# Own-token rounds in 32-column quarters, and another order ahead of the first product, in an eight-core decoder layer

**Trace summary.** The page is one execution under the profiler, slowest core; times in us unless marked ns, Lnnn a source line. Parts: engine busy times, 40 slices in busy tenths (PEclk is TensorE's granted clock), DMA queues, the critical chain, the costliest instruction groups (busy, mean ns, idle before and its releaser), DMA issues.

```text
span 364.9 us, 6160 instructions; the slowest of 8 cores (363.7 to 364.9 us)
## 1 busy us (share of the span) xinstructions
PE 354.9 (97%) x2491; PEld 213.0 (58%) x2491; DVE 177.9 (49%) x372; ACT 148.7 (41%) x256; POOL 43.3 (12%) x79
## 2 busy tenths in 40 slices
PE   7799999999999999999999999999999999999994
PEld 4588557467685787886486767753343544345431
DVE  2854725306859466047437486654431254235701
ACT  3563611037474661275265563745011431223211
POOL 1001004006041130005013050300000000000000
PEclk9999999999999999999999999999999999999998
DMA  7999899393453714062792709899999999999961
GB/s 207 323 305 296 309 295 327 108 317 110 151 196 115 232 52 181 0 155 101 244 322 67 251 31 291 286 294 330 285 341 340 348 360 333 338 341 322 348 221 29
DMA packets 14053, 86.67 MB, mean 238 GB/s; under 512 B 1719, under 2 KB 2759, under 8 KB 4040
## 3 DMA queue, kind: packets, MB, share of 16 engines
q1 hardware_dynamic: 13474, 86.00, 71.6%
q10 hardware_dynamic: 550, 0.27, 0.3%
HBM read 85.73 MB, written 0.26 MB: 236 GB/s over the span
## 4 chain that ended last, share of the span: by engine, by line
PE 95%; DMA 2%; DVE 1%; ACT 0%; SPq 0%; issue 0%
PE bank L1262 26%; PE bank L1272 13%; PE bank L1340 9%; PE bank L1344 8%; PE bank L1341 8%; PE bank L1598 5%; PE bank L1247 4%; PE bank L1252 4%; PE bank L1248 4%; DMA w_raw<-weights_dram 2%; PE bank L1413 2%; PE bank L1390 1%; PE bank L1352 1%; PE bank L1392 1%; PE bank L1391 1%; PE bank L1580 1%
## 5 line engine op out<-in xcount | busy, mean ns | idle before, releaser
L1340 PE MATMUL bank<-h_hi,w_hi 128*128 128x512 f32 x128 | 52.1, 407 | 0.0
L1341 PE MATMUL bank<-h_lo,w_hi 128*128 128x512 f32 x128 | 50.4, 394 | 0.0
L1262 PE MATMUL bank<-w_raw,g_f 128*64 128x512 f32 x160 | 36.5, 598 | 0.0
L1262 PE MATMUL bank<-w_raw,h_own 128*64 128x512 f32 x160 | 36.5, 598 | 0.0
L877 DVE TENSOR_TENSOR w_lo<-w_raw,w_hi 128x2048 fp32r<-128x2048 f32 x12 | 27.3, 2285 | 13.1 <-ACT w_hi L595 13.1
L1344 PE MATMUL bank<-h_hi,w_lo 128*128 128x512 f32 x128 | 32.4, 395 | 0.0
L981 DVE TENSOR_SCALAR f_t<-k_t,hc 128x512 f32<-128x512 f32 x8 | 3.9, 486 | 51.5 <-ACT k_t L745 51.5
L1247 PE MATMUL bank<-w_hi,h_hi 128*128 128x512 f32 x64 | 26.8, 419 | 2.1 <-DVE h_lo L937 2.1
L1340 PEld LDWEIGHTS bank<-h_hi,w_hi 128*128 128x128 f32 x128 | 24.1, 188 | 8.1 <-issue 2.9
L1344 PEld LDWEIGHTS bank<-h_hi,w_lo 128*128 128x128 f32 x128 | 24.1, 188 | 5.7
L568 POOL TENSOR_TENSOR k_t<-k_t,f_t 128x445 f32<-128x445 f32 x8 | 8.1, 1008 | 162.0 <-DVE f_t L986 162.0
(11 more groups left out here) (222 smaller groups left out, 532.0 us busy)
## 6 DMA issues: line engine op xcount, KB each, us to landing
w_raw<-weights_dram SPq DMA_DIRECT2D x77, 1024.0 KB, 13.5
x_in<-x_dram SPq DMA_DIRECT2D x4, 512.0 KB, 11.5
lru_w<-lru_w_dram SPq DMA_DIRECT2D x1, 1024.0 KB, 20.9
v_own<-v_tm ACTq DMA_DIRECT2D x2, 132.0 KB
valid<-there_dram SPq DMA_DIRECT2D x1, 256.0 KB, 23.3
x_own<-x_dram SPq DMA_DIRECT2D x2, 128.0 KB, 13.8
g_post<-gains_dram SPq DMA_DIRECT2D x2, 128.0 KB, 11.2
g_pref<-gains_dram SPq DMA_DIRECT2D x2, 128.0 KB, 9.6
```

What stands on the lines that cost most here:

```text
L1262: ins = MM(acc[OWN * c:OWN * c + OWN, :], x[:, k0 + k, HALO:M], w_raw[RAW_SLOT[tiles[c]]][:, HALF * k:HALF * k + HALF], start=first and k ...
L1340: MM(psum, part_of(w_hi, k), h_hi[:, k, :], start=k == 0, stop=False)
L1341: MM(psum, part_of(w_hi, k), h_lo[:, k, :], start=False, stop=False)
```

**Starting point.**

| | before |
|---|---|
| median of 3 runs | 366.88 us (366.65 to 367.39) |
| time of the profiled execution | 366.7 us |
| its span on the slowest core (others: 363.7 to 364.9) | 364.9 us |
| TensorE busy | 354.9 us (97%) |
| TensorE weight load busy (beside the matmuls) | 213.0 us (58%) |
| VectorE busy | 177.9 us (49%) |
| ScalarE busy | 148.7 us (41%) |
| HBM read | 85.73 MB |
| share of TensorE in the chain that ended last | 95% |
| granted TensorE clock, mean | 0.997 |

**Task.**

```python
h = rmsnorm(x, norm_pre_mix)
xa, ga, q, fz, vi, og, gate_a, gate_b = split(h @ w_in, 8 parts of 1024)
ya = rg_lru(causal_dwconv(xa)) * gelu(ga)             # over all tokens before
yb = norm(hgrn2(q, fz, vi)) * hg_norm_g * silu(og)    # over all tokens before
mix = sigmoid(gate_a) * (ya @ w_branch_a) + sigmoid(gate_b) * (yb @ w_branch_b)
x = x + rmsnorm(mix @ w_out, norm_post_mix)
up = causal_dwconv(rmsnorm(x, norm_pre_ffn) @ w_up)   # 3 taps, 2 * 2816 columns
u_gate, u_val = split(up)
x = x + rmsnorm((gelu(u_gate) * u_val) @ w_down, norm_post_ffn)
```

**Modification.** An own round becomes four matmuls in 32-column quarters of the array, with 512 columns each: two groups of 32 tokens for each of the two weight tiles. Ahead of the first product, VectorE makes h_lo of the first four blocks before w_hi of the first tile, and that of the other four behind w_lo of it. Five matmuls of the identity, whose result isn't read, stand behind the first turn.

```diff
-            def turn_lo(t):
-                for b in range(2):
+            def turn_lo(t, blocks=range(2)):
+                for b in blocks:
...
             h_scale(0)
+            turn_lo(0, [0])
             dve.wait_ge(w_landed[RAW_SLOT[0]], 16)
             V.tensor_scalar(w_hi[0][:, :], w_raw[RAW_SLOT[0]][:, :], 1.0, None, ALU.mult).then_inc(hi_ready, 1)
-            turn_lo(0)
             split_lo(TILE["v0a"])
+            turn_lo(0, [1])
             h_scale(1)
...
             turn(0)
+            keep_warm(5, 5)
...
             def own_rounds(tiles, x, k0, acc, first, last, blocks=range(KT)):
 
                 for k in blocks:
-                    for c in range(2):
-                        ins = MM(acc[OWN * c:OWN * c + OWN, :], x[:, k0 + k, HALO:M],
-                                 w_raw[RAW_SLOT[tiles[c]]][:, HALF * k:HALF * k + HALF],
+                    for q in range(4):
+                        t = HALO + Q * (q % 2)
+                        ins = MM(acc[Q * q:Q * q + Q, :], x[:, k0 + k, t:t + Q],
+                                 w_raw[RAW_SLOT[tiles[q // 2]]][:, HALF * k:HALF * k + HALF],
                                  start=first and k == 0, stop=last and k == KT - 1, skip_group_check=True)
                 return ins
```

**Forecast.** The prediction took TensorE to bound the kernel, 354.9 us busy of a 364.9 us span. From 366.9 us it took 2.8 us for borders and 0.8 us for the head, giving 363.3 us, range 361.4 to 366.2.

**After the run.** The kernel now needs 0.53% less time.

| | before | after |
|---|---|---|
| median | 366.88 us (366.65 to 367.39) | 364.75 us (364.65 to 365.46), 4 runs |
| ratio to before, 95% interval | | 0.9947, [0.9933, 0.9962] |
| span of the profiled execution, slowest core | 364.9 us | 363.0 us |
| spans of the eight cores | 363.7 to 364.9 us | 361.1 to 363.0 us |
| TensorE busy | 354.9 us | 353.0 us |

The kernel is 2.1 us faster, where 3.6 us were forecast; 364.75 us lies inside the range that was given with the forecast. The spread between cores grew from 1.2 to 1.9 us: set side by side with the profiled execution of before, core 2's span is 3.5 us shorter and core 6's 1.2 us. A plain fp32 matmul is two records in the trace, so a group of own rounds (four rounds) was 16 records and is 32 now. The forecast calls one set of such records, 0.43 us, a round; a group has eight of them.

A forecast was written before the change was run, and what follows sets the result against it.

The forecast's parts named there:

- Quarters overlap as the halves did: Own rounds: 512-column quarters stream as many columns as two 64-wide halves, so a round stays near 0.43 us.
- The danger that was named: Own rounds: 512-column quarters overlap worse than the halo's, 208 rounds at 0.02 us more cost 4.2 us: 370.3 us; slower 0.10.
- Borders between own and halo rounds: Where own and halo rounds meet directly, the change of tile width goes: 23 places at 0.12 us save 2.8 us.
- Head, first part: Before the first product: with h_lo's first half ahead of w_hi, it starts at 11.45 us instead of 11.89, 0.4 us.
- Head, second part: First product's slow matmuls: warming matmuls fit into the gap before it and may end the slow stretch earlier.
- Head in all: Start of the kernel: h_lo's earlier first half and the warming matmuls together taken as 0.8 us saved.
- The cap: Head's gain at most near 1.4 us: second tile's w_lo comes at 18.95, its four matmuls would end near 19.9, not 21.3.
- Weights: End of the kernel: DMA nearly at full rate, but the last tile seems some 4 us early, so little is given back.

**Why the time fell, and by less than was forecast.**

**The main cause.** The kernel took 364.75 us against 366.88 us before, because groups of matmuls that follow one another on TensorE now have the same tile width. Own rounds (the products for a core's 64 own tokens) had been two 64-column halves, halo rounds (those for 32 tokens that begin with the two before them) four 32-column quarters, and each change of width between neighbours cost 0.11 to 0.15 us: at 15 borders from own to halo rounds the own group went from 3.58 to 3.45 us, and at 8 of 9 from halo to own rounds the halo group lost 0.11 to 0.15 us. From the first own round to the down product TensorE's stretch fell from 299.4 to 297.1 us on most cores, and it did so as well in a kernel with the quarters alone and the head of before, which took 365.47 us. The Trainium skill says the same of the cause, in "TensorEngine Tiling (Array Packing)", Key Properties: "Changing tiling mode (not just tile) drains the TensorE"; the trace agrees, with 0.13 us a border.

**The forecast's steps, one by one.** It said 363.3 us, between 361.4 and 366.2. The direction and the main mechanism were right; the start of the first product and the landing of the last weights were not.

- *Quarters overlap as the halves did, so a set of matmul records (one pass of 512 columns over the whole array) stays at 0.43 us.* Right: a group of own rounds beside another 32-column group took 3.43 to 3.46 us for 8 times 0.43, and where a 128-wide group follows it 3.57 us (3.59 before). The danger that was named, 0.02 us more per set and 370.3 us in the end, did not arise.
- *Borders between own and halo rounds: 23 x 0.12 = 2.8 us.* The mechanism was right and the sum too large. Old borders gave about 3.1 us (15 x 0.14 and 9 x 0.115), more than was forecast, which hid a part of the miss. But only the borders that would go were counted, not those that would come: the attention's product of keys and values has 64-column halves, stood behind 64-column own rounds in seven of eight heads, and now meets 32. Its border cost 7 x 0.085 us ahead of it and 8 x 0.05 us in it, 1.0 us in all. The other neighbours together gave 0.2 to 0.3 us more, and 2.36 us remained. With that product put in quarters too, the stretch fell by another 1.2 us, to 295.9 us.
- *Head, first part: with the first half of h_lo made ahead of w_hi, the first product starts at 11.45 us in place of 11.89, 0.4 us.* This step failed. (h_lo is the low part of the activations, w_hi the high part of the first weight tile; VectorE makes both, and TensorE's first product needs both.) The first product starts at 11.53 to 12.61 us on the eight cores, where it had started at 11.17 to 12.01: 0.3 us later in the mean. On five of the eight cores VectorE now waits for ScalarE's h_hi with the first weight tile already landed (it stands idle for 0.93 us on core 1), and w_hi, which it used to make in that time, is ready only at 11.3 to 12.4 us on the eight cores (before, the first half of h_lo, then the last of what the product needs, was ready at 11.1 to 11.95).
- *Head, second part: the warming matmuls (matmuls of the identity ahead of the first product) may end the slow stretch earlier.* It did end earlier in the kernel with both edits of the head. On core 2 of the kernel before TensorE had waited 2.08 us, and the matmuls from 11.9 us on stood 0.43 us apart after a first distance of 0.59; so they did on every core, at least up to the seventh. In the changed kernel TensorE goes from the warming matmuls to the first product with 0.38 us of idle time on core 6 and none on the others, and the distance is down to 0.23 to 0.24 us from the second matmul (core 6) to the sixth (core 4) on. What follows the first product could start at 15.44 us in place of 16.53, mean of the cores. 512 columns in 0.43 us are 1.2 GHz, the lower of the two clock levels; 0.23 us belong to the upper one, 2.4 GHz, at which 512 columns would take 0.21. The granted clock reads 1.00 for 12 to 17 us in both kernels, so the lower level is to be seen only in the spacing. "TensorE: Matmul & The Clock Gate" of the Trainium skill, Part 1, gives N ÷ 1.2 GHz cold, 426.7 ns for 512 columns, and 215.7 ns warm; the spacing of before agrees with the first, 0.43 us, and that after it is slightly above the second, 0.23 us.
- *Head in all: 0.8 us, below a cap of 1.4 us.* This term came out smaller where the head stood alone: with its part alone the kernel took 366.35 us, 0.3 us below before, with an interval that touches no change. The cap was read on one core, the slowest, and on that core the first own round began 25.14 us behind the start of the second tile's w_hi. On six of the eight cores of the kernel before the distance was 23.91 to 23.94 us: they had already stood waiting for that tile's landing, at 14.7 to 15.6 us, and a faster first product ends in a longer wait. With the new head the distance is 23.91 to 23.94 us on every core of every profiled execution. So the new head takes off 1.2 us on the core where the slow stretch outlasted the landing most, 0.35 us on one other, and nothing on the six. And a part is lost further on: with the head's part alone the first halo rounds waited on four cores, up to 1.55 us, for a copy that ScalarE makes only after a weight tile that lands late.
- *Weights: the last tile comes some 4 us before its use, so little is given back.* This step failed. In the kernel before, the last tile landed 1.9 to 3.9 us ahead of its use, on six of the eight cores less than the 3.6 us that were to be gained. And its landing did not move along with TensorE: its load was issued 2.5 us earlier (324.44 in place of 326.96 us, mean of cores), TensorE was ready for the tile at 353.3 to 354.4 us in place of 356.0 to 357.1, and the tile landed at 352.3 to 355.2 us, where it had landed at 352.5 to 354.6. From 263 us on the DMA engines are busy for 90% or more of every slice of the profile's page, at 322 to 360 GB/s before and 323 to 358 after. The changed kernel waits for weights in its last stage on two to four of its cores and loses up to 1.2 us; freed of the last four tiles' loads it takes 364.29 us against 365.06 us beside it on the same chip. The Trainium skill, "HBM Reference", Specifications (TRN2), states an effective share of about 358 GB/s for each core when both cores of an HBM domain stream; of the nine slices from 263 to 345 us of the changed kernel eight lie below it, at 323 to 350 GB/s, and one at 358.

**The sum, put right.** Borders 2.36 us, head 0.3 us: 366.9 - 2.7 = 364.2 us, which is what the kernel takes when the last weights aren't in its way (364.3 us). What is given back to the landing of the weights, here about 0.5 to 0.8 us, makes 364.75 to 365.06 us. The slowest of eight cores counts, and each of them loses at another place: at the second tile (landing 14.2 to 15.8 us), at the tile that ScalarE takes ahead of its copy (up to 1.2 us), or at the last tiles. The quarters alone gave only 1.2 us (365.47 us), although the stretch was 2.3 us shorter on six of eight cores.

**Left open.** The order of h_lo and the warming matmuls weren't tried apart; the traces show only that the first product starts later, and so speak against the order. The head's worth isn't settled: 0.3 us beside the old own rounds (366.35 us), but 0.7 to 0.8 us beside the quarters (ratios to before 0.9947 and 0.9950 with it, 0.9969 without it, from different chips, with intervals that just overlap). In the sum above, the kernel with the quarters alone gives back 1.1 us, more than the changed kernel, and no run shows why. Nor was it tried whether the second tile's earlier load would let the head's gain through.

**What to carry to other kernels.**

When a group of matmuls gets another tile width, list the neighbours on both sides and count the borders that appear as well as those that vanish; here a border between own and halo rounds was worth about 0.13 us, and a third of the gain was taken back by a neighbour that nobody had changed. Before TensorE's saving is booked, take the moment at which the last weights land as fixed when the DMA engines are busy without a pause, and ask on every core, not on the slowest, how far ahead of their use that is. A bound in the head is read in the same way: if the distance from a tile's landing to a later event is the same on six of eight cores, it is the landing that sets it. And before one operation is put ahead of another on an engine, look at when the input of each is ready: here the one that was put first had to wait for its input, and the other had its own already.

**What the runs showed of the hardware.**

- A change of tile width in either direction between 32 and 64 columns costs: 0.11 to 0.15 us between own and halo groups of 512 and 256 columns, and 0.085 us and 0.05 us on the two sides of the product with 128 columns.
- Four 32-column quarters with 512 columns each stream as fast as two 64-column halves (0.43 us per set of records), though matmul and weight load records double.
- The eight cores start their first own rounds up to 1.6 us apart in one execution of the same program (38.17 to 39.81 us), as the second weight tile lands at 14.2 to 15.8 us. So one core's head is a poor basis for a term of less than 1 us.
- A wait of 0.25 to 0.5 us for a tile within an accumulation costs TensorE 0.5 to 0.9 us of its stage, more than the idle time that is shown.
- With the DMA engines busy without a pause, the last of 77 weight tiles landed at 353.2 to 353.9 us (means of the cores) in each of the six profiled executions with all loads, while TensorE was ready for it at anything from 353.0 to 356.6 us (means).
